# Expert blocks of 32 rows, four side by side, with weights refilled part by part; a grouped dt projection, a later differential turn, and residue copies

**Profile.** The page is one execution under the profiler, slowest core; times in us unless marked ns, Lnnn a source line. Parts: engine busy times, 40 slices in busy tenths (PEclk is TensorE's granted clock), DMA queues, the critical chain, the costliest instruction groups (busy, mean ns, idle before and its releaser), DMA issues.

```text
span 1637.6 us, 14839 instructions
## 1 busy us (share of the span) xinstructions
PE 1455.2 (89%) x5423; PEld 727.9 (44%) x5423; DVE 432.4 (26%) x876; ACT 323.2 (20%) x625; POOL 83.0 (5%) x152
## 2 busy tenths in 40 slices
PE   5999998888799999999999999999983987798992
PEld 2454544433344555545465555644552432233330
DVE  2003334333454774301001023111254111011114
ACT  3013122222262331202202031100210111011112
POOL 2000000000000000000000010000001111111110
PEclk9999999998899999999999999999985999899996
DMA  9013222112131212112112122222117999998974
GB/s 360 28 64 142 103 103 88 52 66 103 54 113 39 78 39 88 54 52 103 52 52 87 54 54 65 82 87 90 58 51 294 393 418 420 419 388 330 394 296 161
DMA packets 89699, 244.47 MB, mean 149 GB/s; under 512 B 10176, under 2 KB 36016, under 8 KB 73904
## 3 DMA queue, kind: packets, MB, share of 16 engines
q1 hardware_dynamic: 80992, 233.09, 37.5%
q0 software_dynamic: 7744, 8.51, 1.5%
q10 hardware_dynamic: 912, 2.16, 0.3%
HBM read 267.79 MB, written 16.83 MB: 174 GB/s over the span
## 4 chain that ended last, share of the span: by engine, by line
PE 81%; DMA 8%; DVE 5%; ACT 3%; issue 1%; ACTq 0%; SPq 0%; DVEq 0%; POOL 0%; POOLq 0%
PE proj_ps L721 20%; PE proj_ps L738 14%; PE proj_ps L718 12%; PE bank L1040 9%; PE proj_ps L743 7%; DMA branchT<-in_w_expert_up 5%; PE bank L1055 4%; PE bank L990 3%; DMA w_ring<-in_w_in 1%; PE bank L1029 1%; PE bank L915 1%; PE bank L868 1%; PE proj_ps L647 1%; PE bank L816 1%; PE bank L937 1%
## 5 line engine op out<-in xcount | busy, mean ns | idle before, releaser
L721 PE MATMUL proj_ps<-hT,w_ring 128*128 128x512 f32 x736 | 327.2, 605 | 2.9 <-DMA w_ring<-in_w_in 2.9
L738 PE MATMUL proj_ps<-hT,w_ring 128*128 128x512 f32 x512 | 227.9, 598 | 0.9 <-DVE branchT L1625 0.9
L721 PEld LDWEIGHTS proj_ps<-hT,w_ring 128*128 128x128 f32 x736 | 141.9, 194 | 180.5 <-issue 176.4
L718 PE MATMUL proj_ps<-w_ring,hT 128*128 128x512 f32 x448 | 201.0, 608 | 6.6 <-DMA w_ring<-in_w_in 4.4
L738 PEld LDWEIGHTS proj_ps<-hT,w_ring 128*128 128x128 f32 x512 | 96.8, 192 | 117.1 <-issue 114.8
L718 PEld LDWEIGHTS proj_ps<-w_ring,hT 128*128 128x128 f32 x448 | 101.9, 229 | 103.4 <-issue 80.4
L743 PE MATMUL proj_ps<-branchT,w_ring 128*128 128x512 f32 x256 | 115.1, 592 | 0.0
L1112 ACT ACTIVATE arena<-proj_ps 128x512 f32<-128x512 f32 x70 | 41.5, 593 | 360.8 <-PE proj_ps L721 227.5
L1040 PE MATMUL bank<-hT,arena 128*64 128x512 f32 x192 | 92.5, 638 | 12.4 <-DMA branchT<-in_w_expert_up 12.4
L1040 PE MATMUL bank<-branchT,arena 128*64 128x512 f32 x192 | 92.5, 638 | 0.0
L1040 PE MATMUL bank<-w_ring,arena 128*64 128x512 f32 x384 | 86.9, 606 | 3.2 <-DMA w_ring<-in_w_expert_up 1.9
(11 more groups left out here) (395 smaller groups left out, 1337.7 us busy)
## 6 DMA issues: line engine op xcount, KB each, us to landing
w_ring<-in_w_in SPq DMA_DIRECT2D x18, 2048.0 KB, 7.7
w_ring<-in_w_expert_gate SPq DMA_DIRECT2D x24, 1024.0 KB
w_ring<-in_w_expert_up SPq DMA_DIRECT2D x24, 1024.0 KB
arena<-in_w_expert_down SPq DMA_DIRECT2D x24, 1024.0 KB
branchT<-in_w_expert_down SPq DMA_DIRECT2D x24, 1024.0 KB
w_ring<-in_w_ada SPq DMA_DIRECT2D x10, 2048.0 KB, 9.0
w_ring<-in_w_in SPq DMA_DIRECT2D x16, 1024.0 KB, 5.2
hT<-in_w_expert_gate SPq DMA_DIRECT2D x12, 1024.0 KB
```

What stands on the lines that cost most here:

```text
L718: mm = pe.matmul(ps[:], tokens_of(hT[:, k, :], TOKEN_MAJOR[name], m), w[:, k, :], start=(k == 0), stop=(k == KD - 1))
L721: mm = pe.matmul(ps[:], w[:, k, P * m:P * m + P], hT[:, k, :], start=(k == 0), stop=(k == KD - 1))
L738: mm = pe.matmul(proj_ps[0][:], g_slot[slot][:, k, c0:c0 + P], hT[:, k, :], start=(k == 0), stop=(k == KD - 1))
```

**Old kernel.**

| | before |
|---|---|
| time, median of 3 | 1642.76 us |
| time of the profiled execution | 1639.3 us |
| its span | 1637.6 us |
| mean granted TensorE clock | 0.949 |
| TensorE matmul busy | 1455.2 us (89%) |
| VectorE, ScalarE, GpSimd busy | 432.4, 323.2, 83.0 us |
| chain that ended last, TensorE's share | 81% |
| the same, DMA's share | 8% |
| moved by DMA | 244.47 MB |
| first of 40 slices (projection weights, 2 KB pieces) | DMA 0.9 busy, 360 GB/s |
| expert steps (runs of the eviction of gate and up) | 24 |

**Reference program.**

```python
(z, xbc, dt_raw, q_b, k_b, v_b, q_c, k_c, v_c, q_d, f_d, i_d, g_d, gate_logits) = jnp.split(h @ w_in, IN_OFFSETS, axis=-1)
dt = jax.nn.softplus(dt_raw.astype(f32) + dt_bias.astype(f32))        # 8 columns
...
# differential attention, per block of 128 queries
attn = pr[:, :, 0] - lam * pr[:, :, 1]
return jnp.einsum("bhqk,bkhe->bqhe", attn, vf)                         # then RMS norm over each head
...
# dilated attention, groups (window, dilation) (128, 1), (512, 4), (2048, 16)
return t.reshape(b, sub_len, dil, DIL_HPG, dh).transpose(0, 2, 1, 3, 4).reshape(b * dil, sub_len, DIL_HPG, dh)
...
# experts: rows sorted by expert into padded blocks
hid = jax.nn.silu(xb @ w_gate[e]) * (xb @ w_up[e])
return hid @ w_down[e]
```

**Change tried.** Expert blocks have 32 rows instead of 64, and a step works on four of them side by side, one for each column. There is one set of weights instead of two alternating ones: the same four 3 MB places, each now used in every step. The first half of gate and up (in k), the second half, and the down weights are three parts with a semaphore each, and each part of all four columns is refilled once the step has used it; the pieces of a gate or up load are 4 KB a partition instead of 8 KB. The limit of steps falls from 40 pairs to 24. dt is projected in four groups of 32 columns side by side in the array with hT as the moving operand, added up by a small matmul (sum_dt), and xbc_b comes before xbc_a. The turn of a differential tile's output goes into the first head of the next tile, that of the last behind further projection outputs. q and k of dilated groups 1 and 2 are written in residue order by ScalarE's copy out of PSUM, so that the score matmuls read 128 consecutive tokens; those wait for k alone and no longer for v. One temporary tile of the HGRN2 branch lies elsewhere.

```diff
-BLK = 64
+BLK = 32
+COLS = P // BLK
 MAX_BLOCKS = N_EXP + (2 * T - N_EXP) // BLK
 AHEAD = 4
-N_PAIR = -(-MAX_BLOCKS // (2 * AHEAD)) * AHEAD
-N_BLK = 2 * N_PAIR
-MIN_PAIRS = 2 * T // P
-COLS = 4
-LIST_PAIR = N_PAIR + AHEAD
+N_STEP = -(-MAX_BLOCKS // (COLS * AHEAD)) * AHEAD
+N_BLK = COLS * N_STEP
+MIN_STEPS = 2 * T // P
+LIST_STEP = N_STEP + AHEAD
...
-        PROJ = [("z", C_Z, 512, 4), ("xbc_a", C_XBC, 512, 4), ("xbc_b", C_XBC + 512, 264, 3),
+        PROJ = [("z", C_Z, 512, 4), ("xbc_b", C_XBC + 512, 264, 3), ("xbc_a", C_XBC, 512, 4), ("sum_dt", 0, 32, 1),
...
-        work = outputs(*(p[0] for p in PROJ[3:N_BEFORE]))
+        work = outputs(*(p[0] for p in PROJ[4:N_BEFORE]))
         FILL = {"ssd": [work[a:b] for a, b in ((0, 4), (4, 6), (6, 8), (8, 11), (11, 13), (13, 15), (15, 18), (18, 20), (20, 21), (21, 23))],
                 "diff": [work[a:b] for a, b in ((23, 24), (24, 25), (25, 26), (26, 27), (27, 29), (29, 30), (30, 31), (31, 32),
-                                                (32, 33), (33, 35), (35, 36), (36, 37), (37, 38), (38, 39), (39, 41), (41, 44))],
+                                                (32, 33), (33, 35), (35, 36), (36, 37), (37, 38), (38, 39), (39, 40), (40, 41), (41, 44))],
...
-            def pair_weights(q, s, first):
-                e = [sp.value_load(blk_exp[0:1, bass.ds(2 * q + a, 1)], min_val=0, max_val=N_EXP - 1) for a in range(2)]
-                cond = [None, None]
-                if not first:
-                    new = [sp.value_load(blk_new[0:1, bass.ds(2 * q + a, 1)], min_val=0, max_val=1) for a in range(2)]
-                    cond = [n > 0 for n in new]
-                    sp.wait_ge(gu_done, q - 1)
-                for a in range(2):
-                    for half, w in enumerate((w_expert_gate, w_expert_up)):
-                        sp.dma_start(w_wide[2 * s + a][:, half],
-                                     w[0][bass.ds(e[a], 1)].rearrange("a (p k) f -> (a p) k f", k=KD), cond=cond[a]).then_inc(e_loaded[s], 16)
-                if not first:
-                    sp.wait_ge(down_done, 2 * q - 2)
-                for a in range(2):
-                    sp.dma_start(w_down[2 * s + a], w_expert_down[0][bass.ds(e[a], 1)].rearrange("a (p j) d -> (a p) j d", j=2),
-                                 cond=cond[a]).then_inc(down_loaded[s], 16)
-            for s in range(2):
-                pair_weights(s, s, True)
+            n_valid = sp.value_load(n_steps_u[0:1, 0:1], min_val=MIN_STEPS, max_val=N_STEP)
+            def gate_up(c, k_half, e, cond):
+                k = slice(KD // 2 * k_half, KD // 2 * k_half + KD // 2)
+                for g, w in enumerate((w_expert_gate, w_expert_up)):
+                    sp.dma_start(w_wide[c][:, g, k, :], w[0][bass.ds(e, 1)].rearrange("a (p k) f -> (a p) k f", k=KD)[:, k, :],
+                                 cond=cond).then_inc(gu_loaded[k_half], 16)
+            def down(c, e, cond):
+                sp.dma_start(w_down[c], w_expert_down[0][bass.ds(e, 1)].rearrange("a (p j) d -> (a p) j d", j=2), cond=cond)\
+                  .then_inc(down_loaded, 16)
+            first = []
+            for c in range(COLS):
+                first.append(sp.value_load(blk_exp[0:1, c:c + 1], min_val=0, max_val=N_EXP - 1))
+                gate_up(c, 0, first[c], None)
+            for c in range(COLS):
+                gate_up(c, 1, first[c], None)
+            for c in range(COLS):
+                down(c, first[c], None)
             sp.wait_ge(reloads_ready, 1)
-            with sp.Fori(1, N_PAIR // 2) as it:
-                for s in range(2):
-                    q = 2 * it + s
-                    with sp.If(q < n_valid):
-                        pair_weights(q, s, False)
+            with sp.Fori(1, N_STEP) as q:
+                with sp.If(q < n_valid):
+                    e = [sp.value_load(blk_exp[0:1, bass.ds(COLS * q + c, 1)], min_val=0, max_val=N_EXP - 1) for c in range(COLS)]
+                    new = [sp.value_load(blk_new[0:1, bass.ds(COLS * q + c, 1)], min_val=0, max_val=1) for c in range(COLS)]
+                    sp.wait_ge(gu_half_done, q)
+                    for c in range(COLS):
+                        gate_up(c, 0, e[c], new[c] > 0)
+                    sp.wait_ge(gu_done, q)
+                    for c in range(COLS):
+                        gate_up(c, 1, e[c], new[c] > 0)
+                    sp.wait_ge(down_done, 2 * q)
+                    for c in range(COLS):
+                        down(c, e[c], new[c] > 0)
...
+            def dt_rows(ps, w):
+                for r in range(2):
+                    for g in range(4):
+                        k = 4 * r + g
+                        mm = pe.matmul(ps[32 * g:32 * g + 32, :], w[:, k, 232:264], hT[:, k, :], start=(r == 0), stop=(r == 1))
                 return mm
...
+                elif name == "sum_dt":
+                    for a in range(NT):
+                        mm = pe.matmul(ps[:, 8 * a:8 * a + 8], ada_acc[1][:, P * a:P * a + P], dt_quarters[:], start=True, stop=True)
                 elif name.startswith("sum"):
                     mm = sum_quarters(ps, 0, ada_acc[int(name[3:]) % 2])
                 elif (name, m) == ("xbc_b", 2):
-                    for a in range(NT):
-                        for k in range(KD):
-                            mm = pe.matmul(ps[:, 8 * a:8 * a + 8], hT[:, k, P * a:P * a + P], w[:, k, 256:264],
-                                           start=(k == 0), stop=(k == KD - 1))
+                    mm = dt_rows(ps, w)
...
+            def turn_df_o():
+                for j in range(KB):
+                    mm = pe.transpose(bank[4][:, P * j:P * j + P], df_o[:, P * j:P * j + P], ident[:])
+                mm.then_inc(df_oT, 1)
...
-                if h == 0 and i:
+                if h == 1 and i:
                     pe.wait_ge(df_out, i)
                 for b in range(i + 1):
                     mm = pe.transpose(bank[4][:, P * b:P * b + P], df_attn[:, n % 2, P * b:P * b + P], ident[:])
                 mm.then_inc(df_turned, 1)
                 pe.wait_ge(df_copied, n + 1)
+                if h == 0 and i:
+                    pe.wait_ge(df_ready, i)
                 for b in range(i + 1):
                     mm = pe.matmul(bank[5][:, P * h:P * h + P], df_attnT[:, n % 2, P * b:P * b + P],
                                    df_v[:, b, P * h:P * h + P], start=(b == 0), stop=(b == i))
                 mm.then_inc(df_y, 1)
-                if h == DIFF_H - 1:
-                    pe.wait_ge(df_ready, i + 1)
-                    for j in range(KB):
-                        mm = pe.transpose(bank[4][:, P * j:P * j + P], df_o[:, P * j:P * j + P], ident[:])
-                    mm.then_inc(df_oT, 1)
+                if h == 0 and i:
+                    turn_df_o()
+            emit(FILL["diff"][NT * DIFF_H])
+            pe.wait_ge(df_ready, NT)
+            pe.wait_ge(df_copied, NT * DIFF_H)
+            turn_df_o()
...
-                pe.wait_ge(proj_out, out_ready(f"v_b{g}"))
+                pe.wait_ge(proj_out, out_ready(f"k_b{g}"))
                 if g == 0:
                     pe.wait_ge(hg_out, NT)
                 for n, (gg, j, _, tiles, prev) in enumerate(DIL_SCORES):
@@ -912,8 +940,9 @@
                     if n >= 4:
                         pe.wait_ge(dl_masked, n - 3)
                     for c_, a in enumerate(tiles):
-                        mm = pe.matmul(bank[n % 4][:, P * c_:P * c_ + P], tokens_of(dl_q[:, j, :], g, a),
-                                       tokens_of(dl_k[:, j, :], g, a - 1 if prev else a), start=True, stop=True)
+                        key = a - 1 if prev else a
+                        mm = pe.matmul(bank[n % 4][:, P * c_:P * c_ + P], dl_q[:, j, P * a:P * a + P],
+                                       dl_k[:, j, P * key:P * key + P], start=True, stop=True)
...
-            def pair(q, s):
-                pe.wait_ge(e_loaded[s % 2], 32 * (q - s % 2) + 64)
+            def step(q, s):
                 pe.wait_ge(xgT_ready, q + 1)
-                for k in range(KD):
-                    for a in range(2):
-                        mm = pe.matmul(GU_BANK[s % 2][BLK * a:BLK * a + BLK, :], xgT[s % 2][:, k, BLK * a:BLK * a + BLK],
-                                       w_wide[2 * (s % 2) + a][:, :, k, :], start=(k == 0), stop=(k == KD - 1))
-                mm.then_inc(gu_done, 1)
+                for k_half in range(2):
+                    pe.wait_ge(gu_loaded[k_half], 32 * COLS * q + 32 * COLS)
+                    for k in range(KD // 2 * k_half, KD // 2 * k_half + KD // 2):
+                        for c in range(COLS):
+                            mm = pe.matmul(GU_BANK[s % 2][BLK * c:BLK * c + BLK, :], xgT[s % 2][:, k, BLK * c:BLK * c + BLK],
+                                           w_wide[c][:, :, k, :], start=(k == 0), stop=(k == KD - 1))
+                    mm.then_inc((gu_half_done, gu_done)[k_half], 1)
...
```

(97 more changed lines are left out.)

39 lines of the change are left out of this document (16 added, 23 removed).

**Estimate beforehand.** TensorE was taken to set the pace up to about 1220 us, the weight stream behind that. 1642.8 less 24 (mixer) and 15 (experts) gave 1604 us; 1603 us was expected, 8 times in 10 between 1583 and 1622.

**Effect.** Change in run time: -2.8%.

The changed kernel takes 1595.63 us (median of 4, 1594.96 to 1596.57) against 1642.07 us before (median of 4): a ratio of 0.972, 95% interval 0.9703 to 0.9736, or 46 us. The forecast was 1603 us, between 1583 and 1622.

What follows compares the result with a forecast made beforehand.

Steps and rivals of the forecast that it cites:

- The mixer: Stretch before the expert stage: dt 5 us, differential turns 11 us and strided scores 8 us saved, together 24 us.
- The differential turn: Differential branch: turns idle 12.9 us waiting on VectorE; put behind other work, nearly all goes, say 11 us.
- The scores: Dilated branch: strided scores take 22.9 us, the same number of unstrided matmuls 14.0; 8 us saved.
- the weight stream set the pace of the expert stage before: Expert stage before: from 1240 us on DMA is full at about 419 GB/s, TensorE busy 32 of 40 us.
- DMA holds the new stage: Expert stage after: some 15 steps, each 13 to 14 us of TensorE, so DMA alone decides.
- The expert term: Expert stage: idle DMA and end lag gained, smaller pieces and a further split lost; net 14 to 16 us, 15 summed.
- The lag at the end: End of expert stage: last weights at about 1586, TensorE busy beyond 1600; now only a down part and output follow.
- A split of one more expert: Expert stage: one more expert may be split between columns (7 us); 3 us taken off.
- The pieces: Expert weight loads: 4 KB instead of 8 KB pieces lose 1 to 2% of 340 us, 4 us taken off.
- The three parts leave one or two always queued, so the single set hardly starves DMA: Expert stage: weight refills in three parts keep DMA supplied despite one set of weights; no separate size given.
- the way to slower: Expert stage: single set's refill exposed, DMA at 0.81 throughout, some 60 us more, about 1670 us; slower given 0.04.
- and should stay: Whole kernel: TensorE's clock is at full level in most of it and should stay; no size given.

**Why the prediction was right, and which of its steps were not.**

The main cause of the 46 us is work and waiting that TensorE no longer has in the mixer: with the mixer's changes alone the kernel took 1607.8 us against 1640.6, 33 us. Another 12 to 14 us came from the expert stage, because 15 steps of four blocks instead of 24 of two took TensorE's chain off the path: the last matmuls now end 3.7 us behind the last weights instead of 20, while the weight stream itself takes about as long as before, 349 us (1209.2 to 1558.6) against some 347.

- The mixer was forecast at 24 us and gave 30 us in the traces, 33 to 34 us in the run with it alone. Each term was right in kind and small in size. dt was put at 5 us and gave 7.0: its matmuls fell by 5.6 us, from 8.5 to 2.9, and waits for projection weights near it by about 1 us. The differential turn was put at 11 us and gave 11.8; the kernel with the mixer's changes, but the old turn put back, was 11 to 13 us slower. The scores were put at 8 us and the dilated stretch gave 10.1: 8.4 us of matmul time and 2.1 us of waits for the copy of v, a term that the prediction left out.
- That the weight stream set the pace of the expert stage before, with TensorE behind it, was wrong: TensorE's chain of steps was the longer of the two. It was read from a full DMA, at 419 GB/s, beside a TensorE busy 32 of 40 us. But TensorE's other 8 us were for the most part not spare: in each step of 13.1 to 13.25 us it did 6.87 us of gate and up, 1.1 us of turning rows and 3.65 us of down matmuls, and waited out two short copies between engines. The kernel before without reloading any weights was only 19 us faster, and its stage took 319.7 us instead of 343.7. The two were close: the stream's bytes at 419 GB/s are 327 us, an estimate, but they start 23 us earlier. In the trace the chain of waits goes through loads for 85 us of the stage and for nearly all the rest through TensorE's steps and the copies between them. The page's shares of the whole span, TensorE 81% and DMA 8%, leaned the same way.
- That DMA holds the new stage was right, and so were the 15 steps and their length, 13.2 us each with twice the blocks: without its reloads the changed kernel took 1472.75 us, 123 us less. But with one set of weights it is DMA together with the moments at which TensorE frees the parts: with a later refill of half of gate and up the kernel was 38 us slower.
- The expert term was forecast at 15 us, and 14 us were found, but that is partly luck, since misses cancel out. The lag at the end was put at 14 us; the last down matmuls ended some 20 us after the last weights before (1606.2 against about 1586.5) and 3.7 us after them now, 16 us. The idle time of DMA was put at 7.6 us, and 6 us of it went (11 to 5 us while the weights stream). A split of one more expert was taken off with 3 us, where in fact one load fewer was needed, 40 instead of 41, worth 3.146 MB or 7.5 us at 419 GB/s. The pieces were taken off with 4 us. What the prediction had no term for is a rate that falls while DMA counts as full: the weights moved at 392 GB/s in each busy us instead of 412, which for 125.84 MB is 16 us more. Of these some 6 us are the 410 to 414 GB/s of the full stretches instead of 418 to 420, about what the prediction took off for the pieces, and the rest is the slow stretches.
- "The three parts leave one or two always queued, so the single set hardly starves DMA" held for three parts: DMA's share over the stage was 0.97, against 0.90 with one refill of gate and up in 4 KB pieces and 0.80 with 8 KB pieces. It understated how much hangs on it. With the refill of the first half moved behind the second the kernel took 1634.0 us, and with whole parts in 8 KB pieces 1657.4 us, slower than before: the case that the prediction named as the way to slower, at 1670 us, is what the same weight set does without its parts.
- That TensorE's clock is at full level in most of the kernel "and should stay" missed. Where TensorE now waits for weights it is granted 0.80 to 0.94 of 2.4 GHz in stretches of 40 us, over the stage 0.85 against 0.94 before, and down matmuls behind a wait took 5.38 us instead of 3.65. While DMA has other loads queued that need not cost anything, but what it cost was not measured. The last loads of down weights started only when down matmuls of 5.38 us were done, so there 1.7 us lie on the path; the last step itself was not slowed (3.68 us).

What stays open is the fall of the rate to 365 and 369 GB/s in two stretches of the changed kernel with DMA at 0.99. It is no fixed ceiling of 4 KB pieces, since the kernel with one refill of gate and up in such pieces reached 423 in its best slices. But the pieces are not cleared: with one refill of gate and up the weights moved at 375 GB/s in each busy us in 4 KB pieces and at 404 in 8 KB pieces. The low stretches are those with more steps and so more blocks whose expert stays and loads nothing (228 matmuls in 40 us instead of 154 to 188), so fewer loads were queued at a time; whether that, the skipped loads or the row gathers slow the rest was not tried, nor was the changed kernel with its three parts in 8 KB pieces. It is worth up to some 13 us, an estimate (115 us at 365 instead of 412).

**What to carry to other kernels.**

A DMA that is full and an engine that is 80% busy do not say which one holds a stage; the chain of waits within the stage tells more, and a run that leaves the stream out settles it. When more blocks go side by side into the array at the same time a step, the engine's steps fall in number, and the bytes, which stay, become the bound: work out that floor first. A single set of weights can feed such a stage if it is refilled in parts, so that one is queued while another is in use: here the place of one wait in that scheme was worth 38 us.

**What was not expected of the hardware.**

- Four column tiles of 32 cost exactly what two of 64 do: 64 matmuls of 512 columns in 6.87 us against 32 in 6.87 us, at full clock.
- The profile's line on HBM reads does not follow what was moved, and seems to count loads that were skipped: it says 300.82 MB for the changed kernel and just as much for the one without reloads, whose DMA moved 128.11 MB instead of 241.36.
- DMA at a share of 0.97 to 1.02 moved between 356 and 420 GB/s; the share of busy time alone does not tell that a stream runs at its best rate.
